# A hybrid decoder layer on eight cores: keys' x parts stacked in one stationary, decay sums as high and low F32R products, the sigmoid of one SiLU from ScalarE's table, and the natural x loaded behind weight slab 7

### What does this kernel compute?

```python
def mixer_inputs(x, norm_g, w_in, lb, qn_g, kn_g):
    u = rms_norm(x, norm_g) @ w_in
    qa, fa, ia, ga, qb, kb, vb = jnp.split(u, SPLIT_POINTS, axis=-1)
    z = fa.astype(jnp.float32)
    log_lb = jnp.log(jnp.maximum(lb, LB_FLOOR))
    log_f = jnp.logaddexp(log_lb, jnp.log1p(-lb) + jax.nn.log_sigmoid(z))
    ka = (1.0 - lb) * jax.nn.sigmoid(-z)
    qa = jax.nn.silu(qa.astype(jnp.float32))
    ...
    kb = rms_norm(kb.reshape(bsz, length, B_KV_HEADS, B_HD), kn_g)
    vb = vb.reshape(bsz, length, B_KV_HEADS, B_HD)

def step(state, inp):                    # of hgrn2_scan, one chunk
    qc, lfc, kc, vc = inp
    b = jnp.cumsum(lfc, axis=2)
    ...
    new_state = (jnp.exp(b_last[:, :, 0, :])[..., None] * state
                 + jnp.einsum('bhsk,bhsv->bhkv', kc * jnp.exp(b_last - b), vc))
```

### Which lines change?

The two 512-column outputs of the kv slabs had the high and low parts of both tiles as separate stationaries; now the 40 earlier key rows have theirs stacked in one stationary, `keys_s`, and their halves are summed by VectorE (`keys_slab`). The decay sums took the float32 log decays as they were; now they take F32R high and low parts of them against F32R masks. The SiLU of qa was built from an exponential, an addition and a reciprocal; now it takes the Sigmoid function. The natural rows of x are loaded behind slab 7, not behind slabs 5 and 6, the constants behind slab 8, and the bias and cache loads five slabs later, since `keys_s` lies where the biases will stand. The diff, with little context (three hunks of names and a constant left out):

```diff
@@ -251,6 +250,8 @@
         own_s = sb("own_s", [P, KD, STAT], F32R)
+        with nc.sbuf_tensor("reg_hr", [P, 6, 1024], F32R) as reg_hr:
+            pass
         reg_h = sb("reg_h", [P, 6, 1024])
@@ -258,10 +259,14 @@
         reg_s0 = sb("reg_s0", [P, 1024])
+        with nc.sbuf_tensor("keys_s", [P, KD, STAT], F32R) as keys_s:
+            pass
         reg_s = sb("reg_s", [P, SB, 1024])
...
         parts = sb("parts", [P, 4, BLK])
+        with nc.sbuf_tensor("masks", [P, C_MASK - C_UA], F32R) as masks:
+            pass
         lv_t = sb("lv_t", [P, 2, 4 * PAIR])
@@ -296,6 +301,7 @@
         va = [reg_h[:, 2, :], reg_h[:, 5, :]]
+        lf_hi, lf_lo = (reg_hr[:, 2, :], reg_hr[:, 5, :]), (reg_hr[:, 0, :], reg_hr[:, 3, :])
         mix = reg_x[:, MORE * SLAB:MORE * SLAB + KD * STAT].rearrange("p (k t) -> p k t", k=KD)
@@ -415,18 +421,17 @@
                 load(i)
-                t = i - 5
-                if t in (0, 1):
+                for t in range(2 if i == 7 else 0):
                     for half in range(2):
...
                             .then_inc(s[f"nat_in{t}"], 16)
-                if i == 7:
+                if i == 8:
                     sp.dma_start(const[:, :], c_all).then_inc(s["const_in"], 16)
-                if i == 16:
+                if i == 21:
                     sp.wait_ge(s["bias_set"], 2)
...
                     sp.dma_start(c_v, cache_v.rearrange("b s c -> s b c")).then_inc(s["cache_in"], 16)
-                k = i - 17
+                k = i - 22
                 if 0 <= k < KVH:
@@ -470,15 +475,16 @@
             pool.wait_ge(s["xl_done"], 8)
+            pool.wait_ge(s["dry_done"], 1)
+            nc.gpsimd.memset(own_s[:, :, OWN:LOW].bitcast(F32), 0.0).then_inc(s["own_rest"], 1)
+            nc.gpsimd.tensor_copy(own_s[:, :, LOW:STAT], xl[0][:, :, 0:OWN].bitcast(F32)).then_inc(s["own_rest"], 1)
+            nc.gpsimd.memset(keys_s[:, :, OWN:LOW].bitcast(F32), 0.0).then_inc(s["own_rest"], 1)
+            nc.gpsimd.tensor_copy(keys_s[:, :, LOW:STAT], xl[1][:, :, P - B_KEYS:P].bitcast(F32)).then_inc(s["own_rest"], 1)
+
+            pool.wait_ge(low_done, 7)
             pool.wait_ge(s["lb_out"], 16)
...
                 pool.dma_start(to, bass.AP(lb_rows.tensor, 1024 * n, [[0, P], [1, 1024]])).then_inc(s["lb_in"], 16)
-            pool.wait_ge(s["dry_done"], 1)
-            nc.gpsimd.memset(own_s[:, :, OWN:LOW].bitcast(F32), 0.0).then_inc(s["own_rest"], 1)
-            nc.gpsimd.tensor_copy(own_s[:, :, LOW:STAT], xl[0][:, :, 0:OWN].bitcast(F32)).then_inc(s["own_rest"], 1)
-            nc.gpsimd.memset(bias[:, :, OWN_P:OWN], 0.0).then_inc(s["bias_set"], 1)
-            nc.gpsimd.memset(s_bias, NEG).then_inc(s["bias_set"], 1)
-
             pool.wait_ge(s["ssq_done"], 1)
@@ -489,6 +495,10 @@
             def at(i):
+                if i == 16:
+                    pool.wait_ge(s["used"], end("kv"))
+                    nc.gpsimd.memset(bias[:, :, OWN_P:OWN], 0.0).then_inc(s["bias_set"], 1)
+                    nc.gpsimd.memset(s_bias, NEG).then_inc(s["bias_set"], 1)
                 if i == 21:
@@ -583,6 +593,12 @@
                 if i == 6:
+                    act.wait_ge(s["xl_done"], 8)
+                    nc.scalar.activation(keys_s[:, :, 0:OWN], xh[1][:, :, P - B_KEYS:P].bitcast(F32), ACT.Copy).then_inc(s["own_high"], 1)
+                if i == 11:
+                    act.wait_ge(s["const_in"], 16)
+                    nc.scalar.activation(masks[:, :], const[:, C_UA:C_MASK], ACT.Copy).then_inc(s["masks_set"], 1)
+                if i == 8:
                     act.wait_ge(s["line_done"], 1)
@@ -607,9 +623,9 @@
                     nc.scalar.activation(kv_a[:, :], bank[6][:, :], ACT.Copy, scale=rs[:, 0:1]).then_inc(s["kv_done"], 1)
-                    nc.scalar.activation(kv_b[0:B_KEYS, :], bank[5][0:B_KEYS, :], ACT.Copy, scale=rs[0:B_KEYS, 2:3])\
-                        .then_inc(s["kv_done"], 1)
-                    act.wait_ge(s["kv_done"], 2)
+                    nc.scalar.activation(parts[0:B_KEYS, 1, :], bank[5][LOW:STAT, :], ACT.Copy).then_inc(s["kv_done"], 1)
+                if i == 18:
+                    act.wait_ge(s["kv_done"], 3)
                     sq = parts[:, 2, :]
@@ -621,9 +637,12 @@
                         ins.then_inc(s["w_done"], 1)
-                if i == 16:
-                    act.wait_ge(s["lf_done"], 1)
-                    nc.scalar.activation(own_lf[0:LOW], lf[0][0:LOW], ACT.Copy).then_inc(s["own_lf_high"], 1)
+                if i in (15, 16):
+                    t = i - 15
+                    act.wait_ge(s["lf_done"], t + 1)
+                    nc.scalar.activation(lf_hi[t], lf[t], ACT.Copy).then_inc(s["lf_high"], 1)
+                if i == 15:
+                    nc.scalar.activation(own_lf[0:LOW], lf[0][0:LOW], ACT.Copy).then_inc(s["lf_high"], 1)
                 if i == 18:
@@ -799,11 +818,6 @@
-                if n == 0:
-                    act.wait_ge(s["sum_done"], 3 + j)
-                    nc.scalar.activation(parts[0:OWN, 2 + j, :], to[0:OWN, BLK * j:BLK * j + BLK], ACT.Exp, scale=nrs[0:OWN, 0:1])\
-                        .then_inc(s["sig_done"], 1)
-                    return
                 act.wait_ge(s["sum_done"], 3 + n + j)
@@ -893,10 +907,6 @@
                 dve.wait_ge(s["sig_done"], n + j + 1)
-                if n == 0:
-                    e = parts[0:OWN, 2 + j, :]
-                    link(nc.vector.tensor_scalar(e, e, 1.0, E_MAX, ALU.add, ALU.min))
-                    link(nc.vector.reciprocal(e, e))
                 nc.vector.scalar_tensor_tensor(out=to[0:OWN, cols], in0=to[0:OWN, cols], scalar=rs[0:OWN, 0:1],
@@ -974,9 +984,19 @@
                     mean_square(krs[:, :, :], krs[:, :, :], HD).then_inc(s["k_ms"], 1)
+                if i == 16:
+                    dve.wait_ge(s["lf_high"], 2)
+                    tt(own_lf[LOW:P], lf[0][0:LOW], own_lf[0:LOW].bitcast(F32), ALU.subtract).then_inc(s["lf_low"], 1)
+                    dve.wait_ge(s["lf_low"], 1)
+                if i in (16, 17):
+                    t = i - 16
+                    dve.wait_ge(s["lf_high"], 2 * t + 1)
+                    tt(lf_lo[t], lf[t], lf_hi[t].bitcast(F32), ALU.subtract).then_inc(s["lf_low"], 1)
                 if i == 17:
-                    dve.wait_ge(s["own_lf_high"], 1)
-                    tt(own_lf[LOW:P], lf[0][0:LOW], own_lf[0:LOW].bitcast(F32), ALU.subtract).then_inc(s["own_lf_low"], 1)
+                    dve.wait_ge(s["kv_done"], 2)
+                    link(tt(kv_b[0:B_KEYS, :], bank[5][0:B_KEYS, :], parts[0:B_KEYS, 1, :], ALU.add))
+                    nc.vector.tensor_scalar(kv_b[0:B_KEYS, :], kv_b[0:B_KEYS, :], rs[0:B_KEYS, 2:3], None, ALU.mult)\
+                        .then_inc(s["kv_done"], 1)
                 if i == 20:
@@ -1234,6 +1254,20 @@
+            def keys_slab(i, q, out, out_keys):
+
+                hi, lo = parts_of(i)
+                pe.wait_ge(high_done, i + PIECES)
+                for k in range(4):
+                    for x in (xh, xl):
+                        mm(out, x[0][:, 4 * q + k, :], hi[:, k, :], start=(q == 0 and k == 0 and x is xh), stop=False)
+                    mm(out_keys, keys_s[:, 4 * q + k, :], hi[:, k, :], start=(q == 0 and k == 0), stop=False)
+                pe.wait_ge(low_done, i + 1)
+                for k in range(4):
+                    mm(out, xh[0][:, 4 * q + k, :], lo[:, k, :], start=False, stop=(q == 3 and k == 3))
+                    ins = mm(out_keys, keys_s[:, 4 * q + k, :], lo[:, k, :], start=False, stop=(q == 3 and k == 3))
+                ins.then_inc(s["used"], 1)
+
             def own_slab(i, q, b, slot=range(KD)):
@@ -1290,20 +1324,22 @@
                 pe.wait_ge(s["line_copied"], 2)
-                pe.wait_ge(s["lf_done"], 2)
-                pe.wait_ge(s["kv_done"], 2)
+                pe.wait_ge(s["lf_low"], 3)
+                pe.wait_ge(s["masks_set"], 1)
+                pe.wait_ge(s["kv_done"], 3)
                 for t, terms in enumerate((((C_UA, 0), (C_UBA, 1)), ((C_UB, 1), (C_UAB, 0)))):
...
                         for j, (col, of) in enumerate(terms):
-                            ins = mm(bank[DECAY[t][n]][:, :], const[:, col:col + P], lf[of][:, BLK * n:BLK * n + BLK],
-                                     start=(j == 0), stop=(j == 1))
+                            for lg in (lf_hi, lf_lo):
+                                ins = mm(bank[DECAY[t][n]][:, :], masks[:, col - C_UA:col - C_UA + P], lg[of][:, BLK * n:BLK * n + BLK],
+                                         start=(j == 0 and lg is lf_hi), stop=(j == 1 and lg is lf_lo))
                     ins.then_inc(s["cum_done"], 1)
...
                 pe.wait_ge(s["sums_set"], 1)
-                pe.wait_ge(s["own_lf_low"], 1)
+                pe.wait_ge(s["lf_low"], 1)
                 for n in range(2):
@@ -1540,6 +1576,8 @@
                         pe.wait_ge(s["line_copied"], 2)
+                        pe.wait_ge(s["own_high"], 2)
```

(13 more changed lines are left out.)

### What does the profiler show before the change?

How to read it: one execution, slowest core, us unless ns; L and a number is a source line. 1 busy time by engine, 2 the same in 40 slices (tenths; PEclk the granted TensorE clock), 3 DMA queues, 4 the chain that set the end, 5 groups by cost and what they waited for, 6 DMA issues and landing times.

```text
span 701.5 us, 6586 instructions; the slowest of 8 cores (695.5 to 701.5 us)
## 1 busy us (share of the span) xinstructions
PE 575.5 (82%) x2392; PEld 372.1 (53%) x2392; DVE 566.8 (81%) x442; ACT 461.4 (66%) x407; POOL 19.8 (3%) x37
## 2 busy tenths in 40 slices
PE   9898899999689799797898877767677669877675
PEld 7676566776457466454565444434344426444443
DVE  5733899686997968999999888888888856877777
ACT  3637776674566757777776566767767737666665
POOL 1301000000001000000000000000000000000000
PEclk9999999999899999999999989999999958999999
DMA  7999768978987696999999999999999996999995
GB/s 216 319 319 312 232 234 253 355 247 258 310 259 238 225 308 198 328 347 340 358 319 333 323 331 338 344 353 342 333 339 348 347 334 217 327 344 354 349 335 203
DMA packets 34504, 213.40 MB, mean 304 GB/s; under 512 B 5773, under 2 KB 6477, under 8 KB 9976
## 3 DMA queue, kind: packets, MB, share of 16 engines
q1 hardware_dynamic: 32744, 207.23, 87.9%
q0 software_dynamic: 1728, 5.76, 2.9%
HBM read 210.97 MB, written 2.90 MB: 305 GB/s over the span
## 4 chain that ended last, share of the span: by engine, by line
DMA 29%; DVE 24%; PE 21%; ACT 10%; issue 6%; DVEq 0%; ACTq 0%
DMA raw<-in_weights 29%; DVE wl L847 17%; ACT wh L554 7%; PE bank L1230 4%; PE bank L1245 4%; PE bank L1242 3%; PE bank L1234 2%; PE bank L1253 1%; PE bank L1256 1%; PE bank L1449 1%; PE bank L1298 1%; DVE parts L899 1%; DVE reg_s L1126 1%; PE bank L1272 1%; PE bank L1422 1%
## 5 line engine op out<-in xcount | busy, mean ns | idle before, releaser
L847 DVE TENSOR_TENSOR wl<-raw,wh 128x2048 fp32r<-128x2048 f32 x150 | 341.2, 2281 | 94.6 <-ACT wh L554 89.6
L554 ACT ACTIVATE wh<-raw 128x2048 fp32r<-128x2048 f32 (+1 forms) x149 | 282.0, 1901 | 103.7 <-DMA raw<-in_weights 77.7
L1245 PE MATMUL bank<-wl,own_s 128*104 128x512 f32 x448 | 135.9, 427 | 67.7 <-DVE wl L847 66.7
L1245 PEld LDWEIGHTS bank<-wl,own_s 128*104 128x104 f32 x448 | 72.7, 178 | 127.3 <-DVE wl L847 107.5
L1242 PE MATMUL bank<-wh,own_s 128*104 128x512 f32 x448 | 134.0, 423 | 4.1 <-ACT wh L554 4.0
L847 DVE TENSOR_TENSOR wl<-raw_more,wh 128x2048 fp32r<-128x2048 f32 x43 | 97.7, 2285 | 12.5 <-ACT wh L554 12.2
L554 ACT ACTIVATE wh<-raw_more 128x2048 fp32r<-128x2048 f32 x43 | 81.9, 1911 | 31.6 <-DMA raw_more<-in_weights 22.5
L1242 PEld LDWEIGHTS bank<-wh,own_s 128*104 128x104 f32 x448 | 76.6, 178 | 37.8 <-ACT wh L554 8.5
L1230 PE MATMUL bank<-wh,reg_x 128*128 128x512 f32 (+1 forms) x320 | 78.3, 397 | 3.0 <-ACT wh L554 3.0
L1256 PE MATMUL bank<-wl,reg_x 128*104 128x512 f32 x176 | 52.5, 421 | 24.0 <-DVE wl L847 23.4
L1230 PEld LDWEIGHTS bank<-wh,reg_x 128*128 128x128 f32 (+1 forms) x320 | 58.2, 184 | 20.2 <-issue 3.4
(11 more groups left out here) (280 smaller groups left out, 411.7 us busy)
## 6 DMA issues: line engine op xcount, KB each, us to landing
raw<-in_weights SPq DMA_DIRECT2D x148, 1024.0 KB, 13.7
raw_more<-in_weights SPq DMA_DIRECT2D x43, 1024.0 KB, 13.7
reg_h<-in_x_a SPq DMA_DIRECT2D x4, 256.0 KB, 8.9
raw<-in_weights SPq DMA_DIRECT2D x4, 256.0 KB, 8.4
reg_h<-in_x_b SPq DMA_DIRECT2D x4, 256.0 KB, 9.4
reg_s<-in_state_in POOLq DMA_DIRECT2D x2, 512.0 KB, 9.8
sample_state<-reg_s POOLq DMA_DIRECT2D x2, 512.0 KB, 10.5
qa<-in_n_a SPq DMA_DIRECT2D x1, 512.0 KB, 20.9
```

What stands on the lines that cost most here:

```text
L554: nc.scalar.activation(wh[:, i % WH, cols], raw_of(i)[:, cols], ACT.Copy).then_inc(high_done, 1)
L847: tt(wl[:, i % WL, cols], raw_of(i)[:, cols], wh[:, i % WH, cols].bitcast(F32), ALU.subtract).then_inc(low_done, 1)
L1245: ins = mm(bank[b][0:STAT, :], own_s[:, slot[4 * q + k], :], lo[:, k, :], start=False, stop=(q == 3 and k == 3))
```

### What were the times without the change?

| | before |
|---|---|
| median of 3 runs | 710.82 us (710.25 to 721.42) |
| time of the profiled execution | 703.56 us |
| its span on the slowest core | 701.5 us |
| PE busy | 575.5 us (82%), 2392 instructions |
| DVE busy | 566.8 us (81%), 442 instructions |
| ACT busy | 461.4 us (66%), 407 instructions |
| DMA | 213.40 MB, 304 GB/s on average |
| chain that ended last, by engine | DMA 29%, DVE 24%, PE 21%, ACT 10%, issue 6% |

### What was predicted before the run?

Up to about 250 us TensorE and VectorE in turn were taken to bound the kernel, then the weight stream. Gains of 0.7 + 5.2 + 1 = 6.9 us turn 710.8 into 704 us, between 697 and 711 us.

### Did it help?

New time over old: 0.9905, so faster.

The changed kernel takes 703.58 us (median of 6 runs, 702.01 to 706.33) against 710.82 us, a ratio of 0.9905 with a 95% interval of 0.9878 to 0.9931. That is 7.2 us less; the forecast was 704 us.

A forecast was written before the change was run, and what follows sets the result against it.

The forecast's parts named there:

- The sigmoid: SiLU of qa: two reciprocals, 6.7 us, leave the chain; table loads cost perhaps 1.5 us; gain 5.2 us.
- The decay sums: Decay sums on the chain: F32R products save 3.2 us, new VectorE work takes back about 2.5 us; gain 0.7 us.
- The kv slabs: Four kv slabs before 100 us: 3.7 us less TensorE work, counted as nothing because VectorE's low parts are the chain.
- Natural x: Natural x loaded behind slab 7: slabs 6 and 7 land earlier, squares still last before the sigmoids of f; gain 1 us.
- What is gained early reaches the end: After about 250 us: the weight stream runs earlier by the early stages' gain, which reaches the end nearly whole.
- The sum: Whole kernel: decay sums 0.7, sigmoid 5.2 and natural x 1 us make 6.9 us less, 710.8 to 704 us.

### Why was the prediction right, and where one step missed?

**The main cause** of the 7.2 us is that the SiLU of qa now takes its sigmoid from ScalarE's table. That took two reciprocals of 40x512, 3.36 and 3.35 us each, off VectorE's chain. With this alone the kernel took 704.62 us against 711.78 us on the same chip (ratio 0.987, 0.9819 to 0.9921); with everything else of the change and the old exponential it took 711.34 us (0.997). Below, a slab ends when VectorE has made its low part, and times of slabs are medians of the 8 cores.

**The sigmoid: forecast 5.2 us, found 5.0 us.** From the end of slab 33 to that of slab 42 the kernel before takes 50.0 us, the changed one 45.0 us, on one chip. The forecast set 6.7 us of reciprocals against table loads of 1.28 us, of which the first two would hide and the next two cost about 1.5 us. ScalarE in the changed kernel (timeline, start us, us, engine line op out<-in [idle before <-releaser]):

```profile
165.41 1.28 ACT L690 ACT_TABLE_LOAD   x1
172.41 0.21 ACT L690 ACTIVATE ast<-ast 128x5 f32<-128x5 f32 x1 [5.72 <-DVE ast L928]
...
193.89 1.28 ACT L822 ACT_TABLE_LOAD   x1
195.19 0.72 ACT L822 ACTIVATE parts<-qa,rs 40x512 f32<-40x512 f32 x1
195.93 1.28 ACT L732 ACT_TABLE_LOAD   x1
197.22 0.60 ACT L732 ACTIVATE qb<-bank 104x512 f32<-104x512 f32 x1
```

The load at 165.41 us ran ahead of the wait for the scores and cost nothing; the one before it, at 160.71 us, took up part of a wait for TensorE, which was 1.46 us before and 0.75 us after. The loads at 193.89 and 195.93 us did cost, and VectorE shows it:

```profile
192.66 2.29 DVE L861 TENSOR_TENSOR wl<-raw,wh 128x2048 fp32r<-128x2048 f32 x1
195.95 0.74 DVE L910 SCALAR_TENSOR_TENSOR qa<-qa,rs,parts 40x512 f32<-40x512 f32 x1 [1.00 <-ACT parts L822]
197.85 0.69 DVE L1071 TENSOR_TENSOR reg_h<-qa,qb 104x512 f32<-104x512 f32 x1 [1.17 <-ACT qb L732]
...
200.16 2.29 DVE L861 TENSOR_TENSOR wl<-raw_more,wh 128x2048 fp32r<-128x2048 f32 x1 [0.90 <-ACT wh L564]
```

It waits 1.00, 1.17 and 0.90 us for ScalarE, each just behind these loads: 3.1 us, where the forecast allowed 1.5 us. So the first SiLU block gave 3.8 us (8.24 us from low part to low part before, 4.44 us after), more than was reckoned, since the addition went too. The second gave only 0.6 us (from low part to low part 8.13 us before, 7.50 us after, on the cores shown), as most came back in waits. The last 0.5 us came between slabs 39 and 42. So the size of this term was right with two of its parts off, in opposite directions. The Trainium skill's page "ScalarE: Activation LUTs", section "What ACT_TABLE_LOAD costs", gives 1283 ns for a load and 2.66 us with a drain for every switch of tables; the load agrees, but here the next function begins 1.30 us after its load began (193.89 to 195.19 us), so two switches at the longer figure, an estimate of 5.3 us, would be more than the 3.1 us of waits that the trace shows.

With the sigmoid alone, on another chip, the same slabs took 44.0 us. Between slabs 39 and 42 the whole change takes 1.5 us more than that kernel, and this goes with TensorE's clock: with the sigmoid alone the granted clock from 198 to 217 us was 1.00 on 7 of 8 cores, and these slabs took 15.7 us there; on all 8 cores of the changed kernel it was 0.91, and they took 17.2 to 17.3 us, as did the eighth core with the sigmoid alone, which had 0.91 too.

**The decay sums: forecast a gain of 0.7 us, found a loss of 1.4 us. This step missed.** From slab 14 to slab 33 the kernel before takes 78.6 us, the changed one 80.0 us, on one chip, and with the float32 sums put back 78.9 us on another. The size of the products was right: sixteen F32R products took 3.63 us against 6.87 us. The Trainium skill's page "FP8 and Floating Point Precision", section "TensorE Precision Notes", says that true FP32 takes four passes; the trace is near that, 0.86 us for each of the 8 float32 products and 0.23 us for one in F32R. What was mis-sized is the price of making the parts: the forecast let 2.5 us of VectorE's new work count, and it was 4.3 us. VectorE in the kernel before:

```profile
94.04 2.28 DVE L847 TENSOR_TENSOR wl<-raw,wh 128x2048 fp32r<-128x2048 f32 x1
...
106.20 2.29 DVE L847 TENSOR_TENSOR wl<-raw,wh 128x2048 fp32r<-128x2048 f32 x1
```

And in the changed one:

```profile
92.20 2.28 DVE L861 TENSOR_TENSOR wl<-raw,wh 128x2048 fp32r<-128x2048 f32 x1
...
96.23 2.29 DVE L861 TENSOR_TENSOR wl<-raw,wh 128x2048 fp32r<-128x2048 f32 x1 [0.61 <-ACT wh L564]
98.56 1.22 DVE L989 TENSOR_TENSOR own_lf<-reg_h,own_lf 64x1024 fp32r<-64x1024 f32 x1
99.81 1.23 DVE L994 TENSOR_TENSOR reg_hr<-reg_h,reg_hr 128x1024 fp32r<-128x1024 f32 x1
100.95 2.29 DVE L861 TENSOR_TENSOR wl<-raw,wh 128x2048 fp32r<-128x2048 f32 x1
...
108.63 2.29 DVE L861 TENSOR_TENSOR wl<-raw,wh 128x2048 fp32r<-128x2048 f32 x1
```

Slab 14's low part begins 1.8 us earlier than before (92.20 against 94.04 us) and slab 18's 2.4 us later (108.63 against 106.20 us), so 4.3 us were lost on these cores. Besides the two subtractions of 1.22 us and the 1.1 us for the keys' halves there was a wait of 0.61 us for ScalarE, which now copies the high parts ahead of its slab. The order mattered too: a subtraction of the own rows' decays, 1.22 us, moved from behind slab 16's low part (100.95 us) to ahead of it, where TensorE now waits 2.61 us for that part. The run with float32 sums moved it back as well, so its share is not known by itself.

The rest of the loss goes with TensorE's clock, which the forecast did not reckon with. From 96 to 112 us it was granted 0.89, a mix of its two levels, 2.4 and 1.2 GHz, on 7 of 8 cores of the changed kernel, against 1.00 on all 8 with float32 sums; 16 products of slab 17 took 4.16 to 5.25 us on the cores read, in two profiles, in place of 3.67 us. The 7 cores needed 79.9 to 82.0 us from slab 14 to slab 33, the one that kept 1.00 needed 78.5 us, no more than the 78.6 us before. The changed kernel with the old exponential shows the same, 78.5 us on two cores at 1.00 and 79.9 to 81.7 us on the six others; in the changed kernel's other profile it is less clean, 79.0, 79.0 and 80.6 us at 1.00 and 80.0 to 80.9 us below. So at full clock the parts took back what the shorter products gave, and the fall of the clock made a loss of it. Why the clock fell on some cores and not on others is not shown.

**The kv slabs: forecast nothing, and no gain was seen.** Between 60 and 100 us TensorE was busy 31.90 us in place of 36.35 us on one chip, but VectorE's chain set the pace. No run put the separate stationaries back alone. With stacked keys and float32 sums, slab 18 ended 13.5 us after slab 14, against 12.2 us before, of which the join of the keys' halves is 1.1 us; the granted clock stayed at 1.00 there, so stacking alone did not lower it.

**Natural x: forecast 1 us, found about 2 us early and 0.5 to 0.9 us later on.** The forecast let slabs 6 and 7 land earlier and counted 1 us for it. With the natural rows of x loaded in their old place, slab 6 ended 5.0 us later and slab 14 2.0 to 2.1 us later, but only 0.5 to 0.9 us of that was left at slab 80. So the term was placed rightly, and about right in what was left of it. In the whole change slab 14 ended 2.9 us earlier than in the kernel before, on one chip, which more than covered the loss in the decay sums: slab 33 still ended 1.5 us earlier.

**What is gained early reaches the end, on the core that counts.** The forecast let the weight stream carry the early gain to the end nearly whole. On one chip the gain was 6.6 us at slab 80, 6.3 us at slab 150 and 7.0 us in the time (709.49 to 702.48 us). At slab 190 it was 3.9 us on the median core, but 6.8 us on the slowest (701.4 and 694.6 us), and the slowest core is the time. Why the median cores lose some of it behind slab 150 stays open.

**The sum, 6.9 us, came near the measured 7.2 us in part by luck.** The decay sums were off by about 2 us, and the terms do not add up: with the sigmoid alone, on its chip, slab 33 ended 1.3 us later than in the whole change, yet slab 80 ended at 347.4 us, against 347.5 us, and the kernel took 7.2 us less than the kernel before. So the other terms are not seen on top of the sigmoid.

### What carries over to other kernels?

An engine that prepares a part of every slab stands still for every slow elementwise operation put between two slabs: a reciprocal of 40x512 cost 3.35 us where a multiplication cost 0.74 us, and moving it into ScalarE's function paid although that brought four table loads. Ask of each table load what stands behind it: ahead of a long wait it was free, in a loop that hands work to and fro two loads of 1.28 us each cost 3.1 us of waits. Shortening a product pays only if making its operands costs the engine on the chain less than that: here 3.2 us of TensorE were bought with 4.3 us of VectorE's chain, the keys' join and a wait included. So count the splitting, and where it stands relative to the part that the other engine waits for, and look at the granted clock of each core where TensorE now waits.

### What did the runs show of the hardware that was not expected?

- Chips differ by more than this change is worth: the unchanged kernel took 703.88, 709.49 and 711.78 us on three chips. It was profiled once each on the first two of them: the low part of slab 80 ended at 353.1 and 354.1 us, that of slab 150 at 569.5 and 573.5 us. So 3 us of the difference arise between these slabs, in the weight stream; the cause was not settled.
- A table load is issued ahead of the wait of its function: it ran at 165.41 us, and the function began at 172.41 us.
- TensorE's clock can fall where it gets less work, but not on every core: with float32 sums it was busy 15.59 to 15.85 of 16 us and granted 1.00 on all 8 cores; with the parts it was busy 12.38 to 12.64 us and granted 0.89 on 7 of 8, where the 16 products that followed its wait took 4.16 to 5.25 us in place of 3.65 us on the cores read, in two profiles. The eighth, busy 12.62 us, kept 1.00, and with natural x loaded in its old place 6 of 8 cores kept 1.00 at 12.39 to 12.83 us. What decides it is not shown.
